# Token sums moved from VectorE to GpSimd, and a reordered hand-over, in the second block's gated MLP

### What does this kernel compute?

```python
def conv_gated_mlp(h, w_up, conv_w, conv_b, w_down):
    u = h @ w_up                                   # 512x1024 @ 1024x5632
    S = u.shape[1]
    up = jnp.pad(u, ((0, 0), (CONV_WIDTH - 1, 0), (0, 0)))
    c = conv_b
    for j in range(CONV_WIDTH):
        c = c + conv_w[j] * up[:, j:j + S]
    gate, val = jnp.split(c, 2, axis=-1)
    return (jax.nn.silu(gate) * val) @ w_down      # 512x2816 @ 2816x1024
```

### Which lines change?

The four token sums go from VectorE's `whole_pair` to GpSimd: sums 1 to 3 before its first `gate_sums`, sum 4 behind it, all after a wait for the low parts of the fourth weight chunk. In the last mixed pair, ACT's tap of the second value tile moves ahead of its last copy between banks (`gate_rest`) and of the second gate tap. The first chunk of the down projection takes its token tiles in the order 2, 3, 0, 1 instead of 3, 2, 0, 1; tile 2 is the one that waits for `gate_rest`.

```diff
@@ GpSimd
+            def token_sums(numbers):
+
+                pool.wait_ge(h_lo_done, 4 * T)
+                t1, t2, t3, t4 = (t[:, :, :] for t in t_sums)
+                b11, b12, b21, b22 = ([tokens_of(h, half, tok).bitcast(F32) for h in (h_hi, h_lo)]
+                                      for half, tok in ((0, TOK1), (0, TOK2), (1, TOK1), (1, TOK2)))
+                for n, (t, more, less) in enumerate(((t1, b12, b11), (t2, b22, [t1]), (t3, b22, b12), (t4, b21, [t2]))):
+                    if n + 1 not in numbers:
+                        continue
+                    if n in (1, 3):
+                        pool.wait_ge(t_sum2, n)
+                    link(pool.tensor_tensor(t, more[0], less[0], ALU.subtract))
+                    ins = pool.tensor_tensor(t, t, more[1], ALU.add)
+                    if len(less) > 1:
+                        link(ins)
+                        ins = pool.tensor_tensor(t, t, less[1], ALU.subtract)
+                    ins.then_inc(t_sum2, 1)
...
             norm(3, False)
+            pool.wait_ge(lo_done, 4 * (C_UP2 + 4))
+            token_sums((1, 2, 3))
             gate_sums(0, first=True)
+            token_sums((4,))
@@ ACT, conv_swiglu.mixed_pair
                         hi("S1")
                         hi("A12")
+                    act.wait_ge(val_part, 2 * q + 2)
+                    tap(act_val, 1, ps[:, 3, :], 2 * i + (MT + 1), val_tap)
                     if not last:
-                        second_value(q, i)
                         act.wait_ge(raw_val, 16 * q + 32)
...
-                def second_value(q, i):
-                    act.wait_ge(val_part, 2 * q + 2)
-                    tap(act_val, 1, ps[:, 3, :], 2 * i + (MT + 1), val_tap)
...
                 act.wait_ge(gate_part, SEVEN * q + 7)
                 act.activation(ps[:, 1, TOK1], gate_acc("A", 1), ACT.Copy).then_inc(gate_rest, 1)
                 second_tap(q, q + WHOLE)
-                second_value(q, q + WHOLE)
                 silu(q + WHOLE, 1)
+                act.wait_ge(val_part, 2 * N_MIXED)
@@ VectorE, conv_swiglu
-                def token_sum(n):
...
-                        token_sum(1)
                         dve.wait_ge(conv_cols_done, 1)
                     for m in range(2):
                         gate_taps(i, m, 6 * i + (m + 1))
-                        if i and m == 0:
-                            token_sum(2 * i)
...
                         gated_value(i, m, 6 * i + (2 * m + 3))
-                        if i == 1 and m == 0:
-                            token_sum(3)
@@ TensorE
-            row_products(N_DOWN, C_DOWN2, 2 * N_OUT + N_DOWN, 4, order=(3, 2, 0, 1),
+            row_products(N_DOWN, C_DOWN2, 2 * N_OUT + N_DOWN, 4, order=(2, 3, 0, 1),
                          bank_waits={2: [(gate_rest, N_MIXED)], 0: [(gate_conv, MT)], 1: [(hid_done, 2 * MT)]})
```

### What did one profiled run look like?

The page is one execution under the profiler, slowest core; times in us unless marked ns, Lnnn a source line. Parts: engine busy times, 40 slices in busy tenths (PEclk is TensorE's granted clock), DMA queues, the critical chain, the costliest instruction groups (busy, mean ns, idle before and its releaser), DMA issues. The chain is left out here.

```text
span 1351.1 us, 21951 instructions
## 1 busy us (share of the span) xinstructions
PE 1299.0 (96%) x7792; PEld 1167.6 (86%) x7792; DVE 848.4 (63%) x1557; ACT 686.5 (51%) x1357; POOL 514.2 (38%) x601
## 2 busy tenths in 40 slices
PE   8999999999999999999999997899999999999998
PEld 7999877989999988878999887779889999888877
DVE  4677745789899733364566665436987777633444
ACT  4666744545555532245677675524545555422342
POOL 5555582256555200056757766611121322000000
PEclk9999999999999999999999998999999999999999
DMA  5222113233332322222212322331222331422231
GB/s 178 71 71 78 63 63 94 94 125 95 108 109 93 125 94 93 86 73 68 71 47 63 72 63 73 100 97 63 94 94 84 117 111 63 155 95 98 72 94 63
DMA packets 120639, 120.64 MB, mean 89 GB/s; under 512 B 22732, under 2 KB 107419, under 8 KB 120562
## 3 DMA queue, kind: packets, MB, share of 16 engines
q1 hardware_dynamic: 118464, 112.92, 27.2%
q0 software_dynamic: 2096, 6.71, 1.6%
q10 hardware_dynamic: 2, 0.00, 0.0%
HBM read 117.52 MB, written 2.10 MB: 89 GB/s over the span
## 5 line engine op out<-in xcount | busy, mean ns | idle before, releaser
L2275 PE MATMUL ps<-h_hi,w_hi 128*128 128x256 f32 (+1 forms) x752 | 239.1, 318 | 1.8 <-issue 1.2
L2277 PE MATMUL ps<-h_hi,w_lo 128*128 128x256 f32 (+1 forms) x752 | 238.5, 317 | 0.0
L2276 PE MATMUL ps<-h_lo,w_hi 128*128 128x256 f32 (+1 forms) x752 | 238.3, 317 | 0.0
L1667 DVE TENSOR_TENSOR w_lo<-w_raw,w_hi 128x512 fp32r<-128x512 f32 x164 | 106.2, 695 | 154.7 <-ACT w_hi L1175 154.7
L1175 ACT ACTIVATE w_hi<-w_raw 128x512 fp32r<-128x512 f32 x164 | 92.5, 620 | 186.1 <-PE ps L2493 162.5
L2489 PE MATMUL ps<-w_hi,st_hi 128*128 128x512 f32 x432 | 171.3, 397 | 2.7 <-DVE st_lo L1914 1.9
L2361 PE MATMUL ps<-w_hi,h_hi 128*128 128x384 f32 (+2 forms) x528 | 168.6, 329 | 2.3 <-DVE work L1769 2.0
L2493 PE MATMUL ps<-w_hi,st_lo 128*128 128x512 f32 x432 | 170.5, 395 | 0.0
L2491 PE MATMUL ps<-w_lo,st_hi 128*128 128x512 f32 x432 | 170.4, 394 | 0.0
L2363 PE MATMUL ps<-w_hi,h_lo 128*128 128x384 f32 (+2 forms) x528 | 164.6, 321 | 0.0
L2275 PEld LDWEIGHTS ps<-h_hi,w_hi 128*128 128x128 f32 x752 | 143.0, 190 | 11.2 <-issue 1.4
(11 more groups left out here) (266 smaller groups left out, 2957.5 us busy)
## 6 DMA issues: line engine op xcount, KB each, us to landing
w_raw<-in_w_up_dram SPq DMA_DIRECT2D x25, 1024.0 KB, 5.4
w_raw<-in_w_down_dram SPq DMA_DIRECT2D x22, 1024.0 KB, 4.9
w_raw<-in_w_in_dram SPq DMA_DIRECT2D x72, 256.0 KB, 3.6
w_raw<-in_w_gate_dram SPq DMA_DIRECT2D x11, 1024.0 KB, 5.4
w_raw<-in_w_out_dram SPq DMA_DIRECT2D x8, 1024.0 KB, 5.0
w_raw<-in_w_up_dram SPq DMA_DIRECT2D x16, 512.0 KB, 3.6
w_raw<-in_w_in_dram SPq DMA_DIRECT2D x32, 128.0 KB, 2.9
w_raw<-in_w_ple_gate_dram SPq DMA_DIRECT2D x4, 1024.0 KB, 5.1
```

The costliest lines, as they stand in the source:

```text
L1667: dve.tensor_tensor(w_lo[:, slot, q], w_raw[:, slot, q], w_hi[:, slot, q].bitcast(F32), ALU.subtract).then_inc(lo_done, 1)
L2275: pe.matmul(out_, s_hi, m_hi, start=first and n == 0, stop=False, skip_group_check=True)
L2276: pe.matmul(out_, s_hi, m_lo, start=False, stop=False, skip_group_check=True)
L2277: mm = pe.matmul(out_, s_lo, m_hi, start=False, stop=last and n == len(pairs) - 1, skip_group_check=True)
```

### What were the times without the change?

| | before |
|---|---|
| time, median of 3 runs | 1352.84 us (1352.82 to 1352.92) |
| the profiled execution's own time | 1352.84 us |
| its span in the trace | 1351.1 us |
| TensorE matmul busy | 1299.0 us (96%) |
| VectorE busy | 848.4 us (63%) |
| ACT busy | 686.5 us (51%) |
| GpSimd busy | 514.2 us (38%) |

### Did it help?

Slower: a run takes 0.53% more time than it did.

The change made the kernel slower: 1360.76 us (1359.60 to 1361.59, 6 runs) against 1352.97 us for the kernel before (6 runs, the three of the first table among them), a ratio of 1.0053 with a 95% interval of 1.0040 to 1.0066. The profiled execution took 1360.2 us, its span is 1358.5 us.

A forecast was written before the change was run, and what follows sets the result against it. TensorE was taken to set the pace, with VectorE and ACT hidden behind it. No loss from the sums plus about 1.4 us at the hand-over gave 1352.84+1.4 = 1354.2 us, between 1352.9 and 1357.0 us.

The forecast's parts named there:

- Taking work off VectorE gains nothing: From 925 to 1010 us, moving the token sums off VectorE gives back at most TensorE's half microsecond of idling.
- GpSimd's sums come in time: Sums 1 to 3, eight GpSimd operations from 957.2 us, end at 983 us, before ACT reads the third at 986.6.
- I expect no loss here: Moved token sums and the weight sums behind them, last near 988 us: ACT has time to catch up, no loss.
- The named way to a slower end, 1361 us: All GpSimd operations at contended length: sums end at 991 us, ACT's first-mixed-pair copies some 7 us late, about 1361 us.
- The hand-over to the down projection costs 1.35 us: At the stage's end ACT's moved copy ends at about 1164.3 us, so TensorE starts about 1.35 us late.

### Why was the prediction wrong?

The forecast was 1354.2 us, between 1352.9 and 1357.0; the measured time was 1360.76 us. The main cause: while GpSimd ran the token sums, VectorE's weight splits (the operations that make the low parts of a weight chunk) were shut out for most or all of a GpSimd operation each. Four splits took 10.35 us where the kernel before took 2.49. TensorE idled 1.83 us for that chunk, then ran 3.4 us at half clock, and waited 1.58 us again for the next chunk. With the sums alone moved and the hand-over to the down projection left as it was, the kernel took 1359.34 us against 1353.53; with two of the four sums left on VectorE as well, so that the splits came in time but for some tenths of a us, it took 1353.88 us against 1353.40.

- **Taking work off VectorE gains nothing: right.** In the kernel before TensorE idled for only 0.5 of the 85 us in which VectorE made the sums, so little could be won. VectorE did not even get emptier: with ten operations fewer its busy time over the span rose from 848.4 to 849.7 us, as the held-up ones count as busy.
- **GpSimd's sums come in time: right.** For the first three sums the forecast was eight operations of 3.2 us, ending at 983 us; they took 2.41 to 3.25 us and ended at 979.1. ACT read the first sum at 964.73 us, as before (964.80).
- **"I expect no loss here": the step that failed.** The forecast charged the contention to GpSimd alone, as longer GpSimd operations, and counted VectorE's work as hidden behind TensorE whatever ran beside it. It was VectorE that paid: 2.89 us for a split of about 0.6 us, 3.41 us for a low part of a token sum that takes 1.21 us alone. GpSimd's own operations grew by less, from 2.41 to between 2.73 and 3.25 us. On the Trainium skill's page SBUF — State Buffer, section Who interferes with whom, a VectorE instruction with two SBUF inputs contends with a GpSimd instruction that reads SBUF, the contention is an exclusive lock, and issue order decides which of the two blocks. The trace agrees: the splits started later than the GpSimd operation that held them and ended 0.5 to 0.6 us after it, while VectorE operations with an input in PSUM (the accumulator banks) kept 0.75 us. With each GpSimd operation of the sums cut into two halves a split took 1.78 us.
- **The warning was in the trace before.** It showed a GpSimd operation of 2.09 us beside VectorE (1.29 us alone), which the forecast used, and on VectorE at the same time these two lines:

```profile
971.94 2.20 DVE L2142 TENSOR_TENSOR t_sum<-t_sum,h_lo 128x1024 f32<-128x1024 f32 x1
...
975.62 1.60 DVE L2104 TENSOR_TENSOR hid<-act_gate,act_val 128x512 f32<-128x512 f32 x1
```

The first took 1.23 us elsewhere and the second 0.69, so each was held 0.9 to 1.0 us by GpSimd's sums of weight blocks, of 1.3 to 2.1 us. The operations of the token sums are twice as long, eight of them run back to back, and the next chunk of splits had a deadline: before, its splits ended at 965.75 us and TensorE needed it at 971.6, a slack of 5.9 us; in the kernel after the four splits took 7.9 us longer.

- **The named way to a slower end, 1361 us: the time was near by luck, the mechanism was another.** It had GpSimd's operations all at 4.2 us, and ACT's copies late by 7 us for want of the sums. None of the eight took over 3.25 us and ACT was not held up by them. The loss came through VectorE.
- **The hand-over to the down projection costs 1.35 us: right.** ACT's last copy between banks moved behind a tap, and the tile that needs it came first: TensorE waited 1.24 us for the copy and started the down projection 1.40 us later than the stage's other delays account for. With the hand-over edits alone on the kernel before the trace shows the same wait (1.23 us), and the time was 1354.14 us against 1353.53, an interval that includes no change. With ACT's tap moved but the old tile order the wait was gone.

The sum after the fact, from the same operations in both traces: 3.8 us at the first wait (1.83 us idle, and about 1.6 us from eight matmuls that started 0.43 us apart instead of 0.23 at half clock, the rest a slow start), 1.9 us at the second, 0.35 us from a third wait of 0.9 us, for splits of the first mixed pair, where there had been one of 0.5, and 1.4 us at the hand-over, from start to start of the matmuls around it: together the 7.4 us by which the span grew.

What stays open: why the clock fell behind the wait of 1.83 us and not behind those of 1.58 and 1.24 us.

### What carries over to other kernels?

Moving elementwise work from VectorE to GpSimd was no relief here, where both read two operands from SBUF. Before such a move, price the length of one GpSimd operation onto every VectorE operation that runs beside it, and compare that with the slack to the next deadline of the bounding engine. The trace of the kernel before showed the price already, on VectorE: look for operations that take longer than their twins wherever GpSimd is busy. Where work is moved all the same, move as much as ends before the deadline. Shorter operations lowered the hold-up of each split here (1.78 us instead of 2.89) but moved TensorE's wait from the first deadline (1.83 us) to the second (4.09 us).

### What did the runs show of the hardware?

GpSimd and VectorE operations with two SBUF inputs alternated one by one: behind GpSimd operations of 2.73 to 2.81 us a split took 2.85 to 2.89 us, behind operations half as long, of 1.56 to 1.76 us, it took about 1.78, alone about 0.6. VectorE operations with an input in PSUM took 0.75 us beside GpSimd and without it. After a wait of 1.83 us TensorE's granted clock was 0.50 (1.2 GHz) for about 3.4 us, and a 128x512 matmul took 0.63 us instead of 0.39; after one of 4.09 us it fell too, with 0.51 granted in the window from 988 to 990 us; after waits of 1.58 and 1.24 us it stayed at 1.00.
